# The mixed blocks of a gMLP layer go round four PSUM banks in place of three

**Profiler page.** How to read it: one execution, slowest core, us unless ns; L and a number is a source line. 1 busy time by engine, 2 the same in 40 slices (tenths; PEclk the granted TensorE clock), 3 DMA queues, 4 the chain that set the end, 5 groups by cost and what they waited for, 6 DMA issues and landing times.

```text
span 498.2 us, 9106 instructions; the slowest of 8 cores (496.8 to 498.2 us)
## 1 busy us (share of the span) xinstructions
PE 471.5 (95%) x3842; PEld 452.2 (91%) x3842; DVE 194.1 (39%) x581; ACT 133.9 (27%) x279; POOL 34.2 (7%) x79
## 2 busy tenths in 40 slices
PE   3999999999998999999999999989999999999992
PEld 3999996767998999999999999879999999999992
DVE  1569866876033232232234125432113232232231
ACT  3567525643523111111113313112003111111110
POOL 3000000001028500000002000000110000000000
PEclk9999999999999999999999999999999999999998
DMA  8999324302699999999999999998997999910003
GB/s 229 327 337 306 121 84 121 95 10 77 171 323 337 334 337 336 336 335 328 340 330 330 339 335 338 332 320 230 282 301 198 274 293 301 278 41 1 0 1 43
DMA packets 19112, 117.69 MB, mean 236 GB/s; under 512 B 2176, under 2 KB 3456, under 8 KB 5888
## 3 DMA queue, kind: packets, MB, share of 16 engines
q1 hardware_dynamic: 18352, 115.48, 73.6%
q10 hardware_dynamic: 720, 1.64, 1.3%
HBM read 116.58 MB, written 0.53 MB: 235 GB/s over the span
## 4 chain that ended last, share of the span: by engine, by line
PE 85%; DVE 4%; DMA 4%; ACT 3%; issue 1%; SPq 0%; DVEq 0%
PE ps L457 44%; PE ps L715 16%; PE ps L462 11%; PE ps L807 6%; DMA ring<-wstream 4%; PE ps L677 3%; DVE acc L1077 1%; PE ps L550 1%; PE ps L772 1%; PE ps L662 1%; PE ps L573 1%; PE ps L584 1%; ACT L1004 1%; DVE tB L1315 0%; DVE wl L1038 0%
## 5 line engine op out<-in xcount | busy, mean ns | idle before, releaser
L457 PE MATMUL ps<-hn,ring 128*128 128x130 f32 (+1 forms) x1920 | 226.4, 276 | 1.5 <-issue 0.9
L457 PEld LDWEIGHTS ps<-hn,ring 128*128 128x128 f32 x1920 | 220.4, 191 | 2.4 <-issue 1.2
L715 PE MATMUL ps<-hid,ring 128*128 128x130 f32 x704 | 85.6, 275 | 1.5 <-DVE hid L1236 1.5
L715 PEld LDWEIGHTS ps<-hid,ring 128*128 128x128 f32 x704 | 81.9, 191 | 1.8 <-issue 1.8
L1008 ACT ACTIVATE tC<-tG,par 128x130 f32<-128x130 f32 x44 | 21.8, 496 | 148.6 <-DVE tG L1225 148.6
L1225 DVE TENSOR_TENSOR tG<-ps,rstdN 128x132 f32<-128x132 f32 (+1 forms) x44 | 12.9, 294 | 120.5 <-PE ps L457 115.8
L1077 DVE SCALAR_TENSOR_TENSOR acc<-a,par,acc 128x132 f32<-128x132 f32 x120 | 33.7, 350 | 0.3 <-ACT acc L849 0.3
L807 PE MATMUL ps<-u,ring 128*128 128x130 f32 x256 | 28.8, 274 | 0.0
L807 PEld LDWEIGHTS ps<-u,ring 128*128 128x128 f32 x256 | 28.7, 190 | 0.0
L457 PE MATMUL ps<-hf,ring 128*128 128x162 f32 (+1 forms) x128 | 19.4, 315 | 8.5 <-DMA ring<-wstream 8.5
L457 PEld LDWEIGHTS ps<-hf,ring 128*128 128x128 f32 x128 | 19.0, 206 | 8.5 <-DMA ring<-wstream 8.5
(11 more groups left out here) (174 smaller groups left out, 427.0 us busy)
## 6 DMA issues: line engine op xcount, KB each, us to landing
ring<-wstream SPq DMA_DIRECT2D x101, 1024.0 KB, 19.3
xr<-xo SPq DMA_DIRECT2D x4, 608.0 KB, 15.3
bm<-bias ACTq DMA_DIRECT2D x5, 320.0 KB, 3.4
ring<-wstream SPq DMA_DIRECT2D x2, 512.0 KB, 8.3
ringk<-wstream SPq DMA_DIRECT2D x1, 1024.0 KB, 16.0
ringv<-wstream SPq DMA_DIRECT2D x1, 1024.0 KB, 18.4
bm<-bias SPq DMA_DIRECT2D x3, 320.0 KB, 20.5
wspr<-wsp SPq DMA_DIRECT2D x1, 512.0 KB, 4.2
```

The costliest lines, as they stand in the source:

```text
L457: mm = pe.matmul(out, weights(n, half, k), src[:, k, c0:c1], start=k == 0, stop=k == KB - 1)
L715: mm = pe.matmul(down_bank(m), weights(pair, b % 2, m), hid[:, b % 2, :], start=b == 0 and m % 3 == 0, stop=last)
```

**Timings so far.**

| what | value |
|---|---|
| time, median of 3 runs | 499.66 us (499.47 to 499.72) |
| the profiled execution's own time | 499.98 us |
| its span, slowest core | 498.2 us (cores: 496.8 to 498.2) |
| granted TensorE clock, mean of each core | 0.994 to 0.997 |
| PE, PEld busy | 471.5 us (95%), 452.2 us (91%) |
| DVE, ACT, POOL busy | 194.1 (39%), 133.9 (27%), 34.2 us (7%) |
| HBM read | 116.58 MB, 235 GB/s over the span |

**Reference program.**

```python
def gmlp_mixer(h, w_in, gate_ln_g, gate_ln_b, w_sp, b_sp, w_out):
    B, S, _ = h.shape
    z = jax.nn.gelu(h @ w_in)
    u, v = jnp.split(z, 2, axis=-1)
    v = layer_norm(v, gate_ln_g, gate_ln_b)
    nc = S // GMLP_CHUNK
    v = v.reshape(B, nc, GMLP_CHUNK, GMLP_GROUPS, GMLP_GROUP_DIM)
    causal = jnp.tril(jnp.ones((GMLP_CHUNK, GMLP_CHUNK), dtype=bool))
    w = jnp.where(causal[None], w_sp, 0.0).astype(v.dtype)
    sv = jnp.einsum('gts,bcsgd->bctgd', w, v) + b_sp.T.astype(v.dtype)[None, None, :, :, None]
    y = u * sv.reshape(B, S, GMLP_WIDTH)
    return y @ w_out

def reference(...):
    for layer in range(DEPTH):
        h = rms_norm(x, mix_norm_g[layer])
        ...
            x = x + gmlp_mixer(h, ...)
        h = rms_norm(x, ffn_norm_g[layer])
        x = x + conv_ffn(h, ...)
    return x
```

**Change tried.** The bank of mixed block `b` becomes `4 + b % 4`, where it was `4 + b % 3`, on TensorE and on VectorE. Block `b` then waits for the eviction of block `b - 4`, where it waited for that of block `b - 3`. The order of the work on each engine stays.

```diff
             def mix(b):
                 pe.wait_ge(vn_f, 4)
-                if b >= 3:
-                    pe.wait_ge(sv_out, b - 2)
-                pe.matmul(bank(4 + b % 3, 0, P), vg[:, b * P:(b + 1) * P], wspr[:, b // 2, :], start=True, stop=True).then_inc(sv_done, 1)
+                if b >= 4:
+                    pe.wait_ge(sv_out, b - 3)
+                pe.matmul(bank(4 + b % 4, 0, P), vg[:, b * P:(b + 1) * P], wspr[:, b // 2, :], start=True, stop=True).then_inc(sv_done, 1)
...
             def mixed(b):
                 dve.wait_ge(sv_done, b + 1)
-                dve.scalar_tensor_tensor(out=tB[:, b, 0:P], in0=bank(4 + b % 3, 0, P), scalar=col(C_GG + b), in1=tB[:, b, 0:P],
+                dve.scalar_tensor_tensor(out=tB[:, b, 0:P], in0=bank(4 + b % 4, 0, P), scalar=col(C_GG + b), in1=tB[:, b, 0:P],
                                          op0=ALU.mult, op1=ALU.add).then_inc(sv_out, 1)
```

**Outcome.** Change in run time: -1.0%.

The changed kernel takes 494.42 us (median of 5 runs, 493.90 to 495.41) beside 499.66 us before (median of 5, 499.25 to 500.53). The ratio is 0.990, with a 95% interval of 0.9888 to 0.9912: 5.2 us less.

What follows compares the result with a forecast made beforehand. TensorE was taken to bound the kernel where the change acts, 95% busy. Seven pairs each saving 1.19 - 0.45 us sum to 5.2 us, all on TensorE's path, giving 494.5 us, range 493.8 to 496.6.

Steps and rivals of the forecast that it cites:

- The size of the wait: Mixed pairs beside the u projection: a waiting pair costs 1.19 us, a free one 0.45; seven differences give 5.2 us.
- Whether the wait would vanish: Mixed pairs with four banks: needed evictions end by about 320.30, next pair at 321.5; all seven waits vanish.
- Whether the gain would reach the end: Output projection: its first tile needs the last two y blocks some 3 us in; VectorE needs about 1.2 to 1.6.
- The way to the other side: Weight ring not yet filled, saved pairs become transfer waits, plus contention: about 500.5 us; slower by over 0.2% given 0.02.
- the end of the stream: Weight stream: over near 450 us, some 45 us ahead of the kernel's end, so it has a lead to spare.
- VectorE's order: Mixed pairs: the awaited eviction stands on VectorE behind the just-ended projection block's eviction, leaving TensorE idle 0.51 us, 7 times.

**Why the prediction was right.**

**The main cause.** TensorE bounds this stretch from the first mixed block (a 128x128 by 128 matmul whose result VectorE has to evict from its PSUM bank) to the output projection, and seven of its eight pairs of mixed blocks waited for a bank. With three banks the second block of a pair needs the bank of the first block of the pair before, whose eviction VectorE reaches only after it has evicted the u block that ended just then. With four banks it needs one that was evicted a whole projection block earlier. The stretch fell from 23.11 to 17.86 us on every core, 5.25 us, and the time fell by 5.24 us. That the two agree so closely is partly luck, as the executions after the change spread from 493.90 to 495.41 us; the stretch, which repeats to 0.01 us, is the firmer test. With the four banks kept and only the old wait put back, all of it was lost again (ratio to the kernel before 0.9994, interval 0.9984 to 1.0004).

**The size of the wait.** The prediction took it from the starts of the rows: a pair that waits takes 1.19 us until the next projection block, one that doesn't takes 0.45, seven times the difference is 5.2 us. The measured difference is 5.25 us. The trace's list of waits before gives only 3.6 us for the same seven waits, 0.51 us each. Summing it would have missed 1.6 us: a pair that waits falls into two rows of 0.39 and 0.46 us with 0.51 idle between them, 1.36 us in all, where an unbroken pair is one row of 0.61 us. The difference is 0.75 us, of which 0.51 is shown as idle. The other 0.24 fits an overlap between successive matmuls that is lost when they are broken apart: one matmul instruction lasts 0.275 us in the trace, while an unbroken run starts one every 0.11 us, so that a break costs 0.16 us of overlap, and the second row is 0.07 us longer than the first. The profile models where a matmul ends, so this split is a reading; the distance between starts is measured. With two banks it is much the same: a pair costs 1.00 us more than an unhindered one, and 0.74 us is shown as idle.

**Whether the wait would vanish.** With four banks the prediction left 1.2 us between the evictions' end and the pair that needs their banks. In the trace after, TensorE no longer waits at the mixed blocks. The evictions are done at 320.81 and the next pair starts at 322.04, again 1.2 us.

**Whether the gain would reach the end.** The prediction held that the work behind is TensorE's and that VectorE closes the last pair within 1.2 to 1.6 us of the output projection's start, where some 3 us are allowed. After the change VectorE ends the last product at 336.36 + 0.49 = 336.85, 1.4 us after the start at 335.44, and the output projection has no gap. On the slowest core the time from that start to the end of the span is 158.0 us before (498.2 - 340.16) and 158.3 after (493.7 - 335.44), so the gain was not given back behind the stretch.

**The way to the other side.** The rival was that a faster TensorE would run into the weight stream. From 317 to 340 us the stream rose from 313 to 332 GB/s, and from there on no wait of TensorE for a transfer appears. The reason can be put in numbers of the trace: an unhindered projection block and its pair take 1.79 + 0.45 = 2.24 us, so a pair of weight tiles (1024 KB) lasts TensorE 4.48 us. That makes an estimate of 234 GB/s, and of 293 GB/s where no mixed blocks stand between; both are under what the stream gave. The SyncE queue stood waiting for TensorE to free a slot for 22.9 of these 23 us. The prediction took its comfort from the end of the stream, which it put near 450 us, some 45 us ahead of the kernel's end. That reading was off to the safe side: before the change the stream ends at about 438 us, some 60 us ahead.

**What the prediction left open.** It named VectorE's order as the reason and weighed only the further bank as the remedy. That is one of two. With three banks and the two evictions of a pair moved ahead of the u block's eviction on VectorE, the kernel took 0.9893 of the time of the kernel before (0.9877 to 0.9908), the same gain within the interval, and the stretch took the same 17.86 to 17.87 us. With two banks and VectorE's order as it was, it took 1.0042 of it (1.0025 to 1.0058): the step from three banks to two costs 1.8 us, the step from four to three 5.2 us. So what counts is the place of the awaited eviction in VectorE's queue. The Trainium skill, in Perfetto Trace Analysis, section Optimization Strategy, says that the same gap repeated over a stretch on the engine that should be saturated can mean too few buffers for the next tile. The trace agrees as to the sign, a gap of 0.51 us repeated seven times, and the fourth buffer did close it; the run with three banks and another order shows that the number of buffers wasn't the only cure.

**What to carry to other kernels.**

When a tight rotation of buffers makes the bounding engine wait, look at what stands ahead of the releasing instruction on its own engine. Here either remedy removed the wait: one buffer more, so that the wait reached back past that work, or the eviction moved ahead of it. The second needs no memory. Price such a wait by the distance between starts of the same work with and without it, not by the idle time listed: here that was 0.74 us each time and not 0.51.

**What was not expected of the hardware.**

Breaking a run of short float32 matmuls cost more than the gap shown. With three banks it was 0.24 us each time on top of 0.51 us of idle time, about half as much again, and with two banks 0.26 us on top of 0.74. Otherwise the chip behaved as the rows of before let one compute. The stretch repeated to 0.01 us on all eight cores in each of the five kernels (23.11, 17.86, 23.11, 17.86 and 24.92 us).
